# Output-side weights cast from DRAM to DRAM ahead of use, and one weight load moved ahead of the row stores, in an encoder block

### What does this kernel compute?

```python
h = rmsnorm(x, g_mix)
z = h @ w_in                                  # 1024 -> 2048: q, k (4 heads x 2 x 64), v, u
o_da = diff_attention(q, k, v, lam, slopes)   # two softmaxes per head, ALiBi, 4096 x 4096
o_da = rmsnorm(o_da, g_subln) * (1 - lambda_init)
o_ft = fourier_mix(u, w_ft)                   # Re(FFT over positions and channels), 4 groups
x = x + concatenate([o_da, o_ft]) @ w_out     # w_out 1024 x 1024
h = rmsnorm(x, g_ffn)
up = centred_dwconv(h @ w_up, w_conv, b_conv) # w_up 1024 x 5632, width 3 over positions
gate, val = up[..., :2816], up[..., 2816:]
x = x + (silu(gate) * val) @ w_down           # w_down 2816 x 1024
return rmsnorm(x, g_final)
```

### Which lines change?

w_out and w_down get bfloat16 copies in DRAM, written by three casting transfers on GpSimd's queue behind those of w_up. The loads of `Wout` and `Wdn` read these copies, still on GpSimd's queue, after a wait for them. In SyncE's program of the last phase, the load of a later block's third chunk (`(b + 1) * NCH + 2`) is issued at the end of block b's loads, ahead of the stores of its four row tiles, and the loop of the next block leaves it out.

```diff
--- before.py
+++ after.py
@@ -49,6 +49,8 @@
     gfin_d = dr("g_final", [D])
     y_d = dr("y", [S_LEN, D], F32, "ExternalOutput")
     wup_s = nc.dram_tensor("wup_s", [NCH, 128, 2 * KC * 128], BF16).ap()
+    wdn_s = nc.dram_tensor("wdn_s", [DFF, D], BF16).ap()
+    wout_s = nc.dram_tensor("wout_s", [D, D], BF16).ap()
     y_s = nc.dram_tensor("y_s", [64, 128, 512], BF16).ap()
 
     with ExitStack() as st:
@@ -72,6 +74,7 @@
 
         s_iota0, s_const, s_lam, s_lame = sem("w_iota"), sem("w_const"), sem("w_lam"), sem("w_lame")
         s_wupc, s_wcv = sem("w_upcast"), sem("w_conv")
+        s_wdnc, s_woutc = sem("w_dncast"), sem("w_outcast")
         N_CONST = 5 * 16
 
         with ExitStack() as phab:
@@ -138,6 +141,9 @@
                     for kc in range(KC):
                         for a in range(2):
                             e.dma_start(out=udst[kc, a], in_=usrc[kc, a]).then_inc(s_wupc, 16)
+                    e.dma_start(out=wout_s[:, :], in_=wout_d[:, :]).then_inc(s_woutc, 16)
+                    for c in range(2):
+                        e.dma_start(out=wdn_s[c * (DFF // 2):(c + 1) * (DFF // 2), :], in_=wdn_d[c * (DFF // 2):(c + 1) * (DFF // 2), :]).then_inc(s_wdnc, 16)
 
                 def a_tensor(e):
                     e.wait_ge(s_ident, 1)
@@ -566,8 +572,9 @@
                 e.iota(row_i[:], pattern=[[1, NB1]], base=0, channel_multiplier=64)
                 e.iota(kp_i[:], pattern=[[0, 2], [1, 64]], base=0, channel_multiplier=0)
                 e.iota(t2_i[:], pattern=[[1, 64]], base=0, channel_multiplier=0).then_inc(s_iota, 1)
+                e.wait_ge(s_woutc, 16)
                 for c in range(4):
-                    e.dma_start(out=Wout[:, 2 * c:2 * c + 2, :], in_=wout_d[c * 256:(c + 1) * 256, :].rearrange("(k p) n -> p k n", p=128)).then_inc(s_wo, 16)
+                    e.dma_start(out=Wout[:, 2 * c:2 * c + 2, :], in_=wout_s[c * 256:(c + 1) * 256, :].rearrange("(k p) n -> p k n", p=128)).then_inc(s_wo, 16)
 
             def d_tensor(e):
 
@@ -753,10 +760,15 @@
                     fr = fronts_of(b)
                     for T in fr[0:2]:
                         load_x(T)
+
                     for i in range(NCH):
                         n = b * NCH + i
+                        if i == 0 and b >= 1:
+                            continue
                         if n + 2 < NB * NCH:
                             load_wup(n + 2)
+                    if b < NB - 1:
+                        load_wup((b + 1) * NCH + 2)
                     for j in range(4):
                         store_y(4 * b + j)
                         if j + 2 < len(fr):
@@ -765,8 +777,9 @@
                     e.wait_ge(s_y[slot], 16 * len(range(slot, NT, NX1)))
 
             def f_pool(e):
+                e.wait_ge(s_wdnc, 32)
                 for i in range(NCH):
-                    e.dma_start(out=Wdn[:, i, :], in_=wdn_d[i * 128:(i + 1) * 128, :]).then_inc(s_wd, 16)
+                    e.dma_start(out=Wdn[:, i, :], in_=wdn_s[i * 128:(i + 1) * 128, :]).then_inc(s_wd, 16)
                 for u in range(NB * NCH):
                     b, i = divmod(u, NCH)
                     if i == 0 and b >= 1:
```

### Where does the old version spend its time?

The page is one execution under the profiler, slowest core; times in us unless marked ns, Lnnn a source line. Parts: engine busy times, 40 slices in busy tenths (PEclk is TensorE's granted clock), DMA queues, the critical chain, the costliest instruction groups (busy, mean ns, idle before and its releaser), DMA issues. The chain is left out here.

```text
span 2771.3 us, 56739 instructions; the slowest of 8 cores (2735.0 to 2771.3 us)
## 1 busy us (share of the span) xinstructions
PE 2486.6 (90%) x20476; PEld 1569.9 (57%) x20560; DVE 1293.4 (47%) x2760; ACT 1729.7 (62%) x2212; POOL 274.8 (10%) x252
## 2 busy tenths in 40 slices
PE   5999799989989999899876579999999999998997
PEld 2444455545555555455543357485858585757584
DVE  2443233343324233433337346374747474757573
ACT  3342799989989999899874344253535353535452
POOL 1110000000000000000000023030303021212121
PEclk9999899999999999999986788899999999999999
DMA  9992100000000000000013793141414141424241
GB/s 165 137 141 40 2 2 2 2 1 2 2 2 2 1 2 2 2 2 2 1 18 89 174 219 116 52 154 62 167 62 167 63 160 69 153 77 145 77 138 53
DMA packets 127899, 188.75 MB, mean 68 GB/s; under 512 B 74640, under 2 KB 87568, under 8 KB 126608
## 3 DMA queue, kind: packets, MB, share of 16 engines
q1 hardware_dynamic: 73904, 161.53, 18.2%
q0 software_dynamic: 53728, 23.60, 8.0%
HBM read 183.53 MB, written 36.70 MB: 79 GB/s over the span
## 5 line engine op out<-in xcount | busy, mean ns | idle before, releaser
L356 PE MATMUL pc<-VA,Eb 128*128 128x129 bf16 x8192 | 667.0, 223 | 39.5 <-DVE Oul L485 31.8
L356 PEld LDWEIGHTS pc<-VA,Eb 128*128 128x128 bf16 x8192 | 483.1, 98 | 295.5 <-issue 259.9
L399 ACT ACTIVATE Eb<-pb,colb 128x1024 bf16<-128x1024 f32 x512 | 586.3, 1145 | 65.8 <-PE pb L343 40.3
L399 ACT ACTIVATE Eb<-pa,colb 128x1024 bf16<-128x1024 f32 x512 | 587.2, 1147 | 27.2 <-PE pa L343 25.2
L824 PE MATMUL pc<-Wdn,aT 128*128 128x512 bf16 x1376 | 314.1, 386 | 8.8 <-DVE x L965 5.7
L776 POOL TENSOR_TENSOR aT<-tgv 128x512 bf16<-128x512 f32 x176 | 223.7, 1273 | 887.7 <-ACT tgv L888 877.4
L813 PE MATMUL pa<-mixT,wup 128*128 128x258 bf16 (+1 forms) x1920 | 247.5, 283 | 18.2 <-DMA wup<-wup_s 16.4
L813 PE MATMUL pc<-mixT,wup 128*128 128x258 bf16 (+1 forms) x1920 | 245.0, 280 | 20.7 <-ACT mixT L873 10.1
L824 PEld LDWEIGHTS pc<-Wdn,aT 128*128 128x128 bf16 x1408 | 138.6, 99 | 174.6 <-issue 34.6
L339 PE MATMUL pb<-QT,KT 64*128 64x512 bf16 x1024 | 202.3, 385 | 29.6 <-ACT Eb L399 11.7
L485 DVE COPY Oul<-pc 128x387 f32<-128x387 f32 x180 | 81.8, 510 | 313.3 <-PE pc L356 313.3
(11 more groups left out here) (157 smaller groups left out, 2464.7 us busy)
## 6 DMA issues: line engine op xcount, KB each, us to landing
wup<-wup_s SPq DMA_DIRECT2D x176, 512.0 KB, 3.3
xt<-x SPq DMA_DIRECT2D x32, 512.0 KB, 8.8
x<-x SPq DMA_DIRECT2D x32, 512.0 KB, 4.5
y<-x SPq DMA_DIRECT2D x32, 512.0 KB, 2.6
wup_s<-w_up POOLq DMA_DIRECT2D x16, 704.0 KB, 17.4
y_s<-Yb SPq DMA_DIRECT2D x64, 128.0 KB, 1.8
Y<-y_s SPq DMA_DIRECT2D x16, 512.0 KB, 14.5
Wdn<-w_down POOLq DMA_DIRECT2D x22, 256.0 KB, 33.0
```

Source lines behind the costliest of these rows:

```text
L356: ins = e.matmul(acc_ap(idx), lhsT=Eb[:, si % 3, c, j * 128:(j + 1) * 128], rhs=VA[:, kt, h, :], start=(opens and idx % 3 == 0), stop=(clo ...
L399: e.activation(out=Eb[:, si % 3, :, :].rearrange("p c n -> p (c n)"), in_=ps[:, 0:1024], func=AF.Exp, bias=colb[:, h, a + 28:a + 29], scal ...
```

### How long did it take before?

| what | us |
|---|---|
| time, median of 3 runs | 2754.41 |
| lowest and highest of them | 2747.73, 2983.98 |
| the profiled execution's own time | 2772.86 |
| span of its slowest core (core 4), which the rows are from | 2771.3 |
| spans of its 8 cores | 2735.0 to 2771.3 |
| TensorE busy | 2486.6 (90%) |
| ScalarE, VectorE, GpSimd busy | 1729.7 (62%), 1293.4 (47%), 274.8 (10%) |
| one load of `wup` (512 KB), median from issue to landing, x176 | 3.3 |
| one load of `Wdn` (256 KB in bfloat16), the same, x22 | 33.0 |
| one load of `Wout` (512 KB in bfloat16), the same, x4 | 12.1 |
| `Wdn` loads issued between | 1599.7 and 1610.7 |
| first down matmul | 1731.7 |
| TensorE's waits for `wup` from 1590 to 1665 | 0.8 and 0.5 |

### Faster or slower?

The kernel now needs 0.78% more time.

The changed kernel takes 2772.36 us (median of 7 runs) against 2754.41 us before. The ratio is 1.0078, with a 95% interval of 1.005 to 1.0106: slower by 0.8%. The profiled execution took 2767.08 us. The ratios in this document leave out executions in which a die ran on average at a clearly lower granted clock, such as those of 2983.98 us before and 2811.14 us after.

A forecast was written before the change was run, and what follows sets the result against it. The prediction took TensorE, 90% busy, to bound the last phase, so only its waits counted. 2754 - 13 (early load) - 2 (bfloat16 weights) = 2739 us, 0.6% faster, range 2712 to 2765; within 2%: 0.94.

The forecast's parts named there:

- the one that put the casts off TensorE's path: Before attention: the casts' 23 MB of traffic costs TensorE nothing, GpSimd being idle from about 210 to 276 us.
- The strongest way to slower: Input projection: third new cast waits for the first two, GpSimd leaves at 305, attention starts 29 us late; about 2768 us.
- The load of a block's third chunk of up weights ahead of the row stores: Last phase, starts of later blocks: the hoisted load leaves the path, removing most of about 15.6 us of waits; gain 13 us.
- the first transition: End of the first block: the fourth chunk, now behind the store, lands at about 1807, so 1 to 3 us of waiting stays.
- The bfloat16 weights: Last phase: the w_down load moves half the bytes, easing 1.3 us of waits for up weights beside it; gain 1 to 2 us.

### Why was the prediction wrong?

It forecast 2739 us, 0.6% faster; the kernel came out at 2772 us, 0.8% slower.

**The main cause: the new casts hold up the last loads of x, because they move in very large packets.** The step that failed is the one that put the casts off TensorE's path, at a cost of nothing, since GpSimd is done issuing at about 210 us and idle until attention starts at 276, and since attention leaves the DMA engines nearly empty. Both are so (the second by the profile's page, as the rows it named show GpSimd alone), but neither is what decides. It looked at the engine that issues the casts and at the phase behind them, not at what else was still to be moved. SyncE's queue issues its last two x loads at about 213 and 221 us. In the changed kernel, on the slowest core, those two landed 40.4 and 61.4 us after their issue (the median is 8.4 us), TensorE was busy for 9.18 of the 30 us from 240 to 270, and attention started at 320.7 instead of about 277. Only the four cores whose last w_up casts were issued at 200 to 206 us, with the new ones right behind, were hit: there the first large packet moved at 216 to 226 us, with one or two x loads still out, and their spans were 2743 to 2766 us. On the other four, with issues at 211 to 218, it moved at 232 to 237, when the x loads were in or all but in, and their spans were 2719 to 2722 us. The slowest core is the time.

The two parts of the change were taken apart in runs of their own. With the casts alone, without the early weight load, the kernel took 1.0127 times the time before, and attention started at 316 to 322 us on all cores. With the casts held back until the last x tile was normalized, at about 240 us, it started at 274 to 281, and the slowest core's span was 2733.7 us.

**It is the size of the packets, not the volume.** With the same bytes at the same place, but one row of 2 KB to a packet instead of some 24.6 KB on the mean, the x loads beside them landed in at most 16 us, attention started at 276 to 279 us, and the kernel took 0.9899 times the time before (0.9865 to 0.9932): one stride in a scratch buffer turns the loss into a gain. The packets of the two queues were counted while the first late x load was out (core 5 of the changed kernel, 224 to 251; packets, MB, share of the 16 engines):

```profile
q0 software_dynamic: 113, 2.61, 86.7%
q1 hardware_dynamic: 112, 0.45, 7.8%
```

So many of one as of the other: these are the counts of engines that take one packet from each queue in turn. An x load is 128 rows, so 8 packets on each of 16 engines. A packet of w_down's cast took 3.2 us and one of x 0.17 us; 8 turns make 27 us, and the late x loads landed 27 to 28 us apart. With the casts cut into transfers of 128 rows, in packets of 16 KB, they landed 11 to 12 us apart; with transfers of 64 rows, in packets of 8 KB, they kept up with their issue every 7.4 us. The Trainium skill, "DMA: Bandwidth & Descriptors", section "Queues, rings and completion order", states that each DMA engine goes round its queues packet by packet, and its section "Issuing engines are not separate DMA queues" that transfers of all issuing engines run on the same 16. The 113 to 112 packets agree with both. The page puts some 9 to 17 descriptors into a packet as typical; here a turn was one piece of 22 to 33 KB. With pieces of 2 KB GpSimd's queue moved 446 while SyncE's moved 250 (core 5, 218 to 230), so there a turn was nearer to two pieces.

**The strongest way to slower had the right place and size, and the wrong mechanism.** It let GpSimd wait for room in its queue, leave the input projection at 305 instead of 276, and gave 2768 us. GpSimd issued all three casts within 1.6 us and never waited. That the time came out close to 2768 is luck: the rival added 29 us to 2739, the slowest core lost 44 us on 2721. With casts cut into more packets GpSimd did wait, for 16 to 22 us, and that cost nothing, as it was still done over 40 us before it was needed.

**The load of a block's third chunk of up weights ahead of the row stores was right, and its size too, that in part by luck.** Forecast: 13 us, from waits for these chunks that came to 16.4 us on the core that was read (3.1 us on the core with the fewest). With this part alone the kernel took 0.9929 times the time before (0.9893 to 0.9964), and from the first to the last of its up projections a core took 13.1 us less on the mean of the six that had full clock in both profiled executions. Of these 13.1 us only 8.3 were waits for these chunks (8.4 us before, 0.1 after, on the mean of the six): the core that was read had the most of all. Another 3.4 us were waits for VectorE's part of the activated product, which the forecast didn't name. One term was too cautious: the first transition was to keep 1 to 3 us, as the fourth chunk would then be the one behind the store. With the early load alone at most 0.7 us of waits was left at the starts of the later blocks of any core, and in the changed kernel no wait for up weights at all, so the chunk in front bought enough time for it.

**The bfloat16 weights: right, and small as forecast.** Forecast 1 to 2 us. With the early load alone TensorE still waited 0.3 to 4.0 us for up weights beside the loads of w_down; in the changed kernel it waited for none. The kernel with casts in small packets took 1035.7 us from first to last up projection on the mean of its cores, against 1037.8 us with the early load alone; the loads of w_down landed in at most 19.2 us in the changed kernel instead of 54.0 before (core 0).

Together: an undisturbed core goes from 2737 to 2719 us (core 0), 18 us less where 15 were forecast; the slowest one starts attention 44 us late, which leaves it at 2765.5 us.

### What carries over to other kernels?

An engine that has finished issuing says nothing on when its transfers end, nor on what they do to others: before traffic is moved to a quiet stretch, list the loads of every other queue that are still outstanding there, and how little slack they have. The contiguous casts from DRAM to DRAM went in few packets of 22 to 33 KB, and each packet of an x load waited some 3 us behind one. If such a transfer has to run beside loads that matter, keep its rows apart (pad the scratch buffer: x loads in at most 16 us), cut it into pieces (of 64 rows: at most 16.5 us), or issue it after the last of them (at most 11.5 us). Look at all cores: here 11 us in when the casts were issued, behind a last pair at 200 or at 211, decided between a delay of 44 us and none.

### What did the runs show of the hardware that was not expected?

- A casting copy from DRAM to DRAM of contiguous rows went in packets of 22.5 and 32.8 KB written (256 and 64 of them, 7.86 MB), each of which held its DMA engine for some 3.2 and 4.5 us, and raised the landing of a 512 KB load on another queue from 8.4 us to 40 and 61 us.
- Two queues with work on the same DMA engines got one packet each in turn, small against large: 113 of 22 to 33 KB (a few of them closing ones) to 112 of 4 KB; and 233 to 230 where half of one queue's were closing packets of 4 bytes. With pieces of 2 KB it was 446 to 250.
- In the profiled execution of the kernel before, the granted clock of cores 4 and 5 stood at 0.81 without a break from 1639 to 1801 and to 1794. That is neither of the two levels (1.2 and 2.4 GHz, 0.5 and 1.0), and not a mean of them: a group of 16 up matmuls took 2.12 or 2.13 us there, one like the other, and 1.80 us at the full clock. The other two cores of that die had 0.99 to 1.00 from 1640 to 1760. What TensorE had done before doesn't tell the cores apart: from 1550 to 1600 it was busy for 16.47 us on core 4 and 18.75 us on core 0, which then had the full clock. From first to last up projection cores 4 and 5 took 1084.4 and 1080.3 us, the rest 1047.8 to 1057.2. Core 4 is also the slowest core, from which the rows before were taken. From 1700 on no core of any other profiled execution was under 0.94. Why it came is open; no run was made for it.
